# Delta-rule output of the short tile with swapped operands, and the fourth expert's gate and up weights loaded in halves

**Profiler page.** One profiled execution on the slowest core, in us unless ns is written; L12 is line 12 of the kernel. 1 busy time (PEld: TensorE's weight loads), 2 busy tenths in 40 slices (PEclk: granted clock), 3 DMA queues, 4 the chain that ended last, 5 costly groups with the idle time before them and its releaser, 6 DMA issues.

```text
span 1703.6 us, 27119 instructions
## 1 busy us (share of the span) xinstructions
PE 1239.3 (73%) x12212; PEld 802.8 (47%) x12212; DVE 458.3 (27%) x862; ACT 360.7 (21%) x753; POOL 67.0 (4%) x66
## 2 busy tenths in 40 slices
PE   7999996899666655665665999988485565564664
PEld 6777766774443322322322777874442232232332
DVE  3556434431511101101112257611611100110112
ACT  2344112132121111111112132523121111111112
POOL 0000003300000000000000011000000000000000
PEclk9999976699788878878788899988688887888888
DMA  6243000046779999999999231034789999999996
GB/s 261 99 148 113 1 16 25 3 157 248 290 302 421 420 419 420 420 421 420 422 419 407 80 126 50 1 124 177 316 355 420 418 421 422 420 420 419 422 421 247
DMA packets 72720, 473.26 MB, mean 278 GB/s; under 512 B 5649, under 2 KB 15249, under 8 KB 53777
## 3 DMA queue, kind: packets, MB, share of 16 engines
q1 hardware_dynamic: 70288, 466.68, 67.4%
q0 software_dynamic: 2304, 4.72, 0.8%
HBM read 468.28 MB, written 6.77 MB: 279 GB/s over the span
## 4 chain that ended last, share of the span: by engine, by line
PE 51%; DMA 28%; issue 8%; SPq 6%; DVE 5%; ACT 2%; DVEq 0%; POOLq 0%; ACTq 0%
DMA arena<-in_wu 28%; PE ps L1660 17%; PE ps L2122 11%; SPq L453 6%; PE ps L2057 5%; PE ps L2137 3%; DVE arena L992 2%; PE ps L2250 1%; DVE uT L992 1%; DMA arena<-in_wA 1%; PE ps L1992 1%; PE ps L1697 1%; PE ps L2066 1%; PE ps L1839 1%; PE ps L1787 1%
## 5 line engine op out<-in xcount | busy, mean ns | idle before, releaser
L1660 PE MATMUL ps<-uT,arena 128*128 128x288 f32 x1216 | 309.4, 415 | 1.7 <-DMA arena<-in_wA 1.3
L2122 PE MATMUL ps<-arena,xn 128*32 128x256 f32 x2048 | 161.4, 484 | 151.5 <-DMA arena<-in_wu 112.9
L1660 PEld LDWEIGHTS ps<-uT,arena 128*128 128x128 f32 x1216 | 234.2, 195 | 68.9 <-issue 2.9
L2122 PE MATMUL ps<-arena,uT 128*32 128x256 f32 x2048 | 161.9, 484 | 126.2 <-DMA arena<-in_wu 89.7
L992 DVE TENSOR_TENSOR uT<-uT,ps 128x128 f32<-128x128 f32 (+1 forms) x72 | 21.4, 302 | 720.3 <-ACT uT L887 647.3
L2122 PEld LDWEIGHTS ps<-arena,xn 128*32 128x32 f32 x2048 | 79.7, 138 | 236.2 <-DMA arena<-in_wu 126.9
L2122 PEld LDWEIGHTS ps<-arena,uT 128*32 128x32 f32 x2048 | 83.2, 138 | 205.5 <-DMA arena<-in_wu 100.4
L2137 PE MATMUL ps<-arena,uT 128*32 128x256 f32 x2048 | 125.0, 384 | 21.2 <-issue 15.3
L900 ACT ACTIVATE xn<-ps 32x256 f32<-32x256 f32 x248 | 92.8, 374 | 197.0 <-PE ps L2137 102.1
L887 ACT ACTIVATE uT<-ps 128x128 f32<-128x128 f32 x64 | 17.7, 277 | 501.1 <-PE ps L2122 501.0
L992 DVE TENSOR_TENSOR h<-h,ps 128x1024 f32<-128x1024 f32 (+3 forms) x82 | 75.5, 930 | 145.7 <-PE ps L2146 80.0
(11 more groups left out here) (362 smaller groups left out, 1160.0 us busy)
## 6 DMA issues: line engine op xcount, KB each, us to landing
arena<-in_wg SPq DMA_DIRECT2D x64, 2048.0 KB, 32.5
arena<-in_wu SPq DMA_DIRECT2D x64, 2048.0 KB, 31.4
arena<-in_wd SPq DMA_DIRECT2D x64, 2048.0 KB, 34.6
arena<-in_wA SPq DMA_DIRECT2D x11, 2048.0 KB, 8.0
arena<-in_wC SPq DMA_DIRECT2D x8, 2048.0 KB, 8.2
arena<-in_w_out_ab SPq DMA_DIRECT2D x3, 2048.0 KB, 8.3
arena<-in_w_out_c SPq DMA_DIRECT2D x2, 2048.0 KB, 11.7
arena<-in_w_out_ab SPq DMA_DIRECT2D x2, 1024.0 KB, 7.6
```

Of the source, the lines that this page charges most:

```text
L1660: m_ = MM(ps[:, banks[t % len(banks)], 0:TOK], ring[s][:, k, (t % 4) * P:(t % 4 + 1) * P], uT[:, k, :], start=(k == 0), stop=(k == KD - 1))
L2122: m_ = MM(out, x[:, k, SLOTS * q:SLOTS * (q + 1)], wgub[s][:, :, k, P * g:P * (g + 1)], start=(k == 0), stop=(k == KD - 1))
```

**Starting point.**

| what | value |
|---|---|
| profiled execution | 1705.44 us |
| its span in the profile | 1703.6 us |
| granted clock of TensorE, mean | 0.851 |
| TensorE matmul busy | 1239.3 us (73%) |
| VectorE, ScalarE busy | 458.3 us (27%), 360.7 us (21%) |
| chain that ended last | PE 51%, DMA 28%, issue 8%, SPq 6%, DVE 5%, ACT 2% |
| loads of expert weights, `arena<-in_wu` | 28% of the chain |

**Reference program.**

```python
def gdn_block(s_mat, inp):
    ...
    u = lax.linalg.triangular_solve(a_mat.astype(jnp.float32) + jnp.eye(l, dtype=jnp.float32),
    ...
    qk = jnp.einsum('bthk,bshk->bhts', q, k) * dec_incl.transpose(0, 3, 1, 2)
    o = jnp.einsum('bhts,bhsv->bthv', qk, u) + eg[..., None] * jnp.einsum('bthk,bhkv->bthv', q, s_mat)
    ...
    s_new = s_mat * jnp.exp(gam[:, -1])[:, :, None, None] + jnp.einsum('bshk,bsh,bhsv->bhkv', k, tail, u)

def hier_moe(x, w_group, w_router, w_gate, w_up, w_down):
    ...
    def expert_rows(args):
        xb, e = args
        hid = jax.nn.silu(xb @ w_gate[e]) * (xb @ w_up[e])
        return hid @ w_down[e]
```

**Patch.** The short tile's output puts the 32 token columns on the stationary side (`gDQK`, `gQ`) and 128 value columns on the moving side; heads `j` of one half `a` go to four column groups, that is, partitions `sub(j)` of bank 3. ScalarE copies the 128 x 256 result to `short_rows`, two transposes turn it back into bank 4, and ScalarE copies that to `cat`. The output now has a signal of its own ahead of the state products, and the counts that others wait for rise by one or two.

In each layer the fourth expert (`b == BUFFERS`) has its gate and up weights loaded in two halves of the contraction. The first halves wait for a new semaphore, `gu_half`, which TensorE raises in the middle of the first expert's gate-and-up product; the second halves wait for the end of that product, as the whole load did.

```diff
+        short_rows = gDm.rearrange("p a b -> p (a b)")[:, 0:2 * P]
...
-            sp.wait_ge(S["gdn_o"], TILES)
+            sp.wait_ge(S["gdn_o"], TILES + 1)
             load_rows(ring[2], ins["w_out_ab"], 2, S["out_loaded2"])
...
+            def load_halves(s, e, signal, halves, free, done):
+
+                sp.wait_ge(S[done], free)
+                for k0 in halves:
+                    for buf, w in ((wgb, wg_dram), (wub, wu_dram)):
+                        src = w[bass.ds(e, 1)].rearrange("a p f -> p (a f)")
+                        half = KD // 2 * D_EXP
+                        sp.dma_start(buf[s][:, k0:k0 + KD // 2].rearrange("p a b -> p (a b)"),
+                                     src[:, k0 * D_EXP:k0 * D_EXP + half]).then_inc(signal, 16)
...
                 for b in range(BUFFERS, EXPERTS):
-                    load_expert(b % BUFFERS, l * EXPERTS + b, l * EXPERTS + b - BUFFERS + 1, slots[b % BUFFERS])
+                    e, free, s = l * EXPERTS + b, l * EXPERTS + b - BUFFERS + 1, b % BUFFERS
+                    if b == BUFFERS:
+                        load_halves(s, e, slots[s]["wg"], (0,), l + 1, "gu_half")
+                        load_halves(s, e, slots[s]["wg"], (KD // 2,), free, "gu_ps")
+                        load_expert(s, e, free, slots[s], ("wd",))
+                    else:
+                        load_expert(s, e, free, slots[s])
...
-                nc.scalar.activation(cat[:, 8:16, AT[i]:AT[i] + L], bank(3, 8, P, n=2)[:, :, 0:L], ACT.Copy
-                                     ).then_inc(S["gdn_out"], 1)
+                src = bank(3, 8, P, n=2)[:, :, 0:L]
+                if i == 2:
+                    nc.scalar.activation(short_rows, ps[:, 3, 0:2 * P], ACT.Copy).then_inc(S["gdn_out"], 1)
+                    act.wait_ge(S["gdn_o"], i + 3)
+                    src = bank(4, 8, L)
+                nc.scalar.activation(cat[:, 8:16, AT[i]:AT[i] + L], src, ACT.Copy).then_inc(S["gdn_out"], 1)
...
-                dve.wait_ge(S["gdn_o"], i + 1)
+                dve.wait_ge(S["gdn_o"], 4 if i == 2 else i + 1)
...
-                for hd in range(8):
-                    out = bank(3, 8, P, n=2)[:, hd, 0:L]
-                    MM(out, gU[0:L, hd, :], gDQK[i][0:L, hd, 0:L], start=True, stop=(i == 0))
-                    if i:
-                        MM(out, st[:, hd, :], gQ[i][:, hd, 0:L], start=False, stop=True)
+                if i == 2:
+                    for a in range(2):
+                        for known in range(2):
+                            for j in range(4):
+                                hd = 4 * a + j
+                                out = ps[sub(j), 3, a * P:(a + 1) * P]
+                                if known:
+                                    m_ = MM(out, gQ[i][:, hd, 0:L], st[:, hd, :], start=False, stop=True)
+                                else:
+                                    m_ = MM(out, gDQK[i][0:L, hd, 0:L], gU[0:L, hd, :], start=True, stop=False)
+                    m_.then_inc(S["gdn_o"], 1)
+                else:
...
+                if i == 2:
+                    pe.wait_ge(S["gdn_out"], 3)
+                    for a in range(2):
+                        t_ = nc.tensor.transpose(bank(4, 2, P)[:, a, :], short_rows[:, a * P:(a + 1) * P], ident)
+                    t_.then_inc(S["gdn_o"], 1)
...
-                def gate_up(N, s, n, x, q):
+                def gate_up(N, s, n, x, q, half_free=False):
...
+                        if half_free and k == KD // 2 - 1:
+                            m_.then_inc(S["gu_half"], 1)
                     m_.then_inc(N["gu_ps"], 1)
...
-                        pe.wait_ge(S[f"wgu{s}"], 2 * loaded)
-                        gate_up(S, s, n, xT[c % 2], q)
+                        halved = 32 * (l + (b >= BUFFERS)) if s == 0 else 0
+                        pe.wait_ge(S[f"wgu{s}"], 2 * loaded + halved)
+                        gate_up(S, s, n, xT[c % 2], q, half_free=(b == 0))
```

More of the change, by code:

```diff
@@ L357, in build @@
                      "rt_A rt_R rt_OH rt_tab route_done xn_stored xg_zero xgathered weight_ready "
-                     "xg_T xT_ready wgu0 wgu1 wgu2 wd0 wd1 wd2 gu_ps sg_ready hid_ready "
+                     "xg_T xT_ready wgu0 wgu1 wgu2 wd0 wd1 wd2 gu_ps sg_ready hid_ready gu_half "
                      "hT_ps hidT_ready y_ps y_ready placed_ps h_added ss_set small_loaded "
@@ L871, in head_roots @@
                              "rs_done")
-            act.wait_ge(S["gdn_out"], TILES)
+            act.wait_ge(S["gdn_out"], TILES + 1)
             head_roots(0, cat[:, 8:16, :], rs0)
@@ L1911, in gdn_output @@
                     need(pe, S["gdn_out"], i)
-                for hd in range(8):
-                    out = bank(3, 8, P, n=2)[:, hd, 0:L]
-                    MM(out, gU[0:L, hd, :], gDQK[i][0:L, hd, 0:L], start=True, stop=(i == 0))
-                    if i:
-                        MM(out, st[:, hd, :], gQ[i][:, hd, 0:L], start=False, stop=True)
+                if i == 2:
[10 more added lines that the diff above has]
+                else:
+                    for hd in range(8):
+                        out = bank(3, 8, P, n=2)[:, hd, 0:L]
+                        MM(out, gU[0:L, hd, :], gDQK[i][0:L, hd, 0:L], start=True, stop=(i == 0))
+                        if i:
+                            MM(out, st[:, hd, :], gQ[i][:, hd, 0:L], start=False, stop=True)
                 for hd in range(8):
```

**Outcome.** Change in run time: -0.93%.

The changed kernel took 1687.34 us (median of four runs, 1683.36 to 1693.05) against 1704.63 us for the kernel before: a ratio of 0.9907 with a 95% interval of 0.9881 to 0.9933, so 17.3 us faster. Over all 59 runs of the kernel before and all ten of the changed one the medians are 1703.5 and 1687.9 us, 15.5 us apart. Runs of either kernel spread by 12 to 16 us, so a difference of four runs each is good to a few microseconds only.

The account below looks back on a forecast made before the run. TensorE's weight loads were taken to bound the short tile's products, the weight stream both expert stages. 3.2 + 2.7 + 3.0 = 8.9 us, plus 1 us counted for the clock, gave 1695.5 us, range 1690 to 1700.5.

Parts of the forecast that it names:

- the price put on the clock: State products behind the short tile's thin products: up to 3.5 us more if the clock no longer falls; 1 us counted.
- 3.2 us and 1 us: Short tile, first layer's mixer: about 3.2 us from swapped products less transposes, and 1 us counted for the clock.
- The products: Short tile's output products: bound by weight loads at 5.4 us; swapped, in four column groups, 1.5 us.
- The transposes: Short tile's output: two transposes added on TensorE at about 0.33 us each, 0.7 us taken off the gain.
- nothing but TensorE stands on the chain up to the first expert: From the short tile to the first expert: only TensorE on the chain, with a gain of about 3.2 us.
- The halves: Fourth expert's load in both layers: started at half of the first gate-and-up product, 2.7 and 3.0 us earlier.
- the start of the stream moves its end by as much: Both expert stages: bound by the weight stream, without a hole, so its end moves by the 2.7 and 3.0 us.
- The strongest way to be slower: Output projection at half clock, doubling some 13.9 us, and halved loads streaming no better: about 1713 us; slower given 0.03.

Follow-up runs that it names:

- a second comparison: The changed kernel measured once more, nothing altered, against the kernel before: 1687.93 us against 1702.97 us, ratio 0.9918 (0.9889 to 0.9947).

**Why the prediction was wrong.**

The prediction was 1695.5 us, 8.9 us by its sum and one more for the clock, in a range down to 1690. The kernel took 1687.34 us, 17.3 us less than before. The main cause is the short tile's output, whose stretch in the mixer went from 14.17 to 7.10 us between the two profiled executions: 7.07 of the 14.6 us between their spans. The swapped products in four column groups took 1.41 us in place of 5.40, and TensorE's clock no longer fell behind them, which took 3.5 us out of unchanged instructions; two transposes cost 0.37 us.

**The step that failed is the price put on the clock.** The prediction named the mechanism ("the clock fell to 0.52 in the state products, right behind the thin products; if it no longer falls, up to 3.5 us more") and then counted 1 us of it. That is less than a third of the price, and no row stood behind the share. The two profiled executions show 3.5 us: the state products took 1.98 us in place of 3.51 and the eight projection records behind them 3.44 in place of 5.38. The fall belongs to the old form: five traces with the thin products (32 columns moving against 128 columns of weights) all show a fall to the lower of the two levels, 1.2 GHz; of nine traces with 128 columns moving, one does. With the swapped products run group after group, so that they took 5.34 us, as long as the old ones, the clock stayed at 1.00 and the stretch took 11.02 us: 3.15 us for the clock alone, net of the transposes. With the swapped block done four times, 5.6 us of it, the clock stayed up as well, so it is not the length; each of these two is one trace. And with the state products moved ahead of the thin ones they ran at full clock, 1.98 us, and the fall hit the last thin products and the projection: the state products were victims and not the cause. The price was also a lower bound. In a second trace of the kernel before the clock fell 2.6 us earlier, in the middle of the thin products, and the stretch took 17.18 us, 10.1 us more than in the new form. The short tile's part alone gave 7.3 us against the runs beside it and 8.8 us against the median of all 59 runs before, where 3.2 us and 1 us were forecast. What in the thin form lowers the clock, the few moving columns or the load of 128 columns of weights for them, was not separated: the swap changes both.

**The products: right in size, wrong in reason.** The forecast said that the old products were bound by their weight loads, and took 1.5 us for the swapped ones; they took 1.41. But swapped products in one group after another needed 5.34 us though their loads were busy for only 2.16, and each product took 0.33 us with 32 or with 128 columns moving. The trace of the kernel before speaks against the loads too: on the second tile the same two lines of code load as many columns of weights and take 0.22 us a product. What the two slow cases share is that products over 32 rows and over 128 rows take turns; on the second tile all are 128 rows deep, and in the changed kernel the depth changes only behind every fourth product. So the step from 5.34 to 1.41 us, 3.8 times, holds two things, four groups side by side and fewer changes of depth. At 0.22 us a product the sixteen old ones would have taken some 3.5 us, an estimate by which up to 1.9 of the 4.0 us needed no groups; no run tested it. The Trainium skill, TensorEngine Tiling (Array Packing), section Theoretical Speedup, gives up to four times for one dimension of at most 32; the 3.8 times lie within that, without being a measure of the groups alone. The transposes were put at 0.7 us and cost 0.37. The forecast also said that nothing but TensorE stands on the chain up to the first expert. VectorE's routing of the tokens and a gather of them by DMA (4.42 us) stand on it. Past the routing the gain came undiminished: from the short tile's stretch to the store of the tokens it was 71.95 us before and 71.93 after.

**The halves: right mechanism, size too large.** The forecast took half of the first gate-and-up product as half of its time, 2.7 us (half of 5.61 is 2.8) and 3.0 us. The product begins at half clock and ends at full clock, 3.58 and 1.71 us in the first layer, so the second half was worth 1.73 us there and 2.20 us in the second layer, 3.9 us in place of 5.7. The trace of the kernel before had it already, with a clock of 0.50 in the first 2.8 us of that product and 0.80 in the rest (us, busy us by engine, clock, DMA share, GB/s):

```profile
474.85:477.65 2.80, 2.80 (x28) 1.54 (x32) 1.89 (x5) 0.00 (x0) 0.34 (x1) 0.50 0.43 130
```

That the start of the stream moves its end by as much held: from the fourth expert's load to the stream's end it took 419.1 to 419.7 us with whole and with halved loads, in all traces but that of the block done four times (418.9 and 418.2). With the loads in halves alone the kernel gained 6.8 us (3.7 to 12.9), which does not contradict 4 us and cannot confirm it. Loads in quarters, in eighths and as a quarter and the rest started 1 to 3 us earlier still and lost about as much in the stream (1689.36, 1690.66 and 1688.99 us, beside 1687.93 for halves), so a half was as good as any.

**What no term had: the draw.** The two profiled executions differ by a further 1.4 us ahead of the first changed instruction and by 2.05 us behind the start of the second layer's projection, and neither could be tied to the change. Over fourteen traces the part of the program ahead of the change took between 359.8 and 374.3 us with the same code. The measured 17.3 us, of four runs on each side, holds some of that: a second comparison gave 15.0 us. The term sizes from the traces, 7.1 to 10 for the short tile and about 4 for the loads, make 11 to 14. The rest of the 15.0 to 17.3 us is no larger than the draws, but that it is a draw is not shown. Had the clock been counted in full and the halves at full clock, the sum would have been 3.2 + 3.5 + 3.9 = 10.6 us, about 1694.7 us: nearer, inside the forecast's own range, and still above the measured time. The clock's price is therefore the largest step that failed, and not the whole of the miss.

**The strongest way to be slower**, half clock through more of the output projection and halved loads that stream no better, about 1713 us, did not come. Its own terms do not give that time: 13.9 us added and 3.2 taken from 1705.3 make 1716. The projection behind the new form ran at full clock in all but one of nine traces, and halved loads streamed as fast as whole ones.

**What to carry to other kernels.**

Where a chain runs through TensorE, look for small products that make the clock fall and count the unchanged instructions behind them too: here they held 3.5 us of the gain, almost as much as the products. The exchange of operands alone made these small products no faster (5.34 us against 5.40); look at how far apart their starts lie, and whether neighbours differ in depth, before putting a price on weight loads. A transfer that waits for the end of a product can start in its middle, but read the clock of both halves, and keep the pieces at about a megabyte here: smaller ones started earlier and arrived no sooner.

**What the runs showed of the hardware.**

The same code took 359.8 to 374.3 us up to the short tile on one core, with a mean granted clock of 0.91 in a trace with the first time and 0.88 in the one with the last. The clock changes between its two levels in the stage of small products ahead of the short tile (0.50 to 0.79 in windows of ten microseconds between 260 and 310 us of the trace before). The Trainium skill, TensorE: Matmul & The Clock Gate, Part 1, section What's actually happening, calls the number of slow matmuls run-variable; these traces agree. With runs that spread by 12 to 16 us, a change of half a per cent (8.5 us) needs, by estimate, some ten runs on each side.

Where products over 32 rows and over 128 rows took turns, the two records of a product with 32 columns of weights and 128 moving took 0.33 us, as long as with 128 columns of weights and 32 moving; products of one depth took 0.22 to 0.25 us with 128 columns on both sides. Eight records of one depth in four groups side by side took 0.35 us. That the change of depth is what costs is read from these rows; no run isolated it.

The clock fell behind 5.40 us in which TensorE was busy throughout, with 32 columns moving against 128 of weights, and stayed at 1.00 behind 5.34 us in which it was busy throughout, with 128 moving against 32.
